# Conditioning vectors formed on VectorE as columns, from weights transposed on the host, and all small parameters in one transfer

## The chip, the cores and the metric

The kernel runs on one core of a Trainium2 chip. The metric is the device time of one execution in microseconds. Before the change it is 1534.72 us, the median of 3 runs (1532.95 to 1536.79).

The engines have short names in the profile: PE is TensorE (matmuls, with PEld its weight loads), DVE VectorE, ACT ScalarE, POOL GpSimd, SP SyncE, whose queue issues nearly all transfers from HBM.

## What is computed

A decoder trunk of two layers on a sequence of 256 rows with 1024 features. Each layer is a token mixer (a Mamba-2 head group beside a gated spatial mixer) and a channel mixer (dense in layer 0, top 2 of 8 experts in layer 1). Six vectors of 1024 numbers per layer modulate it; they come from one conditioning vector c. Cut to what matters here:

```python
cond = jax.nn.silu(c)                                    # (1, 1024)
for i in range(DEPTH):                                   # 2 layers
    mod = (cond @ ada_w[i] + ada_b[i])[:, None, :]       # 1024 x 6144 weights
    sh1, sc1, g1, sh2, sc2, g2 = jnp.split(mod, 6, axis=-1)
    h = rms_norm(x) * (1.0 + sc1) + sh1
    ...                                                  # mixer, w_in (20 units), w_out (8 units)
    x = x + (1.0 + g1) * mix
    h = rms_norm(x) * (1.0 + sc2) + sh2
    ...                                                  # dense or experts
    x = x + (1.0 + g2) * f
```

All weights are float32. A matmul of the large weights is done as three (high times high, low times high, high times low), after each weight unit has been split in two halves.

## The kernel before

**Units.** The large weights pass through a ring `raw` of 6 units of 128 x 2048 (1 MB each). For each unit ScalarE makes the high half (`hi`, L513) and VectorE the low half (`lo`, L1209, raw minus high); the halves lie in two pairs `wh`, `wl`, so unit n+2 is split only when TensorE has done with unit n. TensorE runs three matmuls per tile (L766, L767, L768), 5.6 us or so per unit. SyncE's queue issues the load of a unit when `lo` has freed the slot. Order on each engine is that of the program text; every wait is written out by hand.

**The modulation.** Segment s = 6 * layer + seg of the 12 vectors needs 8 blocks of weights, each 128 x 1024 (512 KB; for the first two segments of layer 0 one 128 x 2048 block holds both). The block k holds rows 128k to 128k+127 of the matrix, one row in a partition. VectorE forms `acc = acc + adaw[k] * cond[:, k]` over the whole width (`ada`, L1218 for k = 0, L1221 after it; for the first two segments L1291 and L1294 on `acc0`). What is left is a sum over the 128 partitions: TensorE takes it with 8 matmuls of one column each, with `acc` as weights and a column of ones moving (`mod_columns`, L835; 16 such products for the first two segments, L869). The profile counts two rows of MATMUL for each such float32 matmul. VectorE then adds the bias out of PSUM (`mod_evac`, L1225; L1305 for the first two). `acc` is one buffer: the k = 0 instruction of the next segment waits for the matmuls of this one (`mod_ps`). The weight blocks go through `adaw`, two buffers; SyncE's load of block k waits until block k-2 is used (`ada_used`), and all that stands behind it in SyncE's queue waits with it.

```python
            def ada(layer, seg, k):
                ...
                if k == 0:
                    dve.wait_ge(mod_ps, SEG * layer + seg)
                    dve.tensor_scalar(acc[:], adaw[:, 0], cond[:, 0:1], None, ALU.mult).then_inc(ada_used, 1)
                else:
                    dve.wait_ge(ada_used, a)
                    dve.scalar_tensor_tensor(acc[:], adaw[:, k % 2], cond[:, k:k + 1], acc[:], ALU.mult, ALU.add).then_inc(ada_used, 1)
```

**Where it stands.** The ten later segments are spread by hand. In layer 0's projection (20 units, i = 0 to 19) one block follows `lo` in each of the units 0 to 7; the column sum stands behind unit 9 on TensorE; blocks of the next segment follow in units 9, 10, 11, 13 and 14, its column sum behind unit 16. In layer 1's projection the units 0 to 3 have a block, then the same pattern from unit 9. The output projection of layer 0 takes the blocks of one segment and a column sum behind its unit 6. The dense part is a loop of 5 iterations, each with six units (gate, up, down, twice), eight blocks, and one column sum after its first down unit; VectorE's `mod_evac` stands behind the `lo` of the gate unit of its second half, ahead of four blocks and three more `lo`. That makes ten column sums.

**The parameters.** The convolution weights, three norm weights and `ada_b` arrive as rows of 128 (six transfers per layer, `load_rows`, L330 and L332), are transposed by TensorE (L863) and copied out of PSUM (L1300, L1301). `c` arrives as 8 rows, is transposed (L859), and ScalarE takes its silu (L536).

## Time and profile before

| | |
|---|---|
| median of 3 runs | 1534.72 us |
| the profiled execution: its time | 1533.22 us |
| its span, first to last instruction | 1531.1 us |
| head, to the first large matmul | 39.9 us |
| layer 0, mixer | to about 277 us |
| dense part, with its 5 iterations of 36.6 us | to about 493 us |
| layer 1, mixer | to about 733 us |
| experts | to the end |

The profile is one execution, so sums are made against its 1533.22 us, of which 2.1 us lie around the span. A row of a timeline gives the start in us from the span's start, the duration, the engine (SPq is SyncE's queue), the line of the kernel, what is written and read, how many instructions are merged (x2), and in square brackets how long the engine had been idle and what ended that. Instructions of VectorE overlap a little at their ends, so the distance of two starts is about 0.09 us less than the duration.

### The profile page before, as it was taken

How to read it: one execution, taken by the hardware profiler on the slowest of the kernel's cores; microseconds unless marked ns; L12 is line 12 of the kernel's file. 1: busy time of each engine (PE TensorE's matmuls, PEld its weight loads, DVE VectorE, ACT ScalarE, POOL GpSimd, SP SyncE). 2: the span in 40 equal slices, each digit the busy share in tenths (PEclk: the TensorE clock that was granted, in tenths of full speed). 3: DMA queues.
4: the chain of work that ended last, by engine and by line, in shares of the span. 5: the costliest groups of instructions: out<-in, count | busy, mean ns of one | idle time of the engine just before them, and what ended most of it. 6: DMA issues, size and time to landing. Idle time of an engine off the chain costs nothing.

```text
span 1531.1 us, 21967 instructions
## 1 busy us (share of the span) xinstructions
PE 1412.7 (92%) x8056; PEld 1201.3 (78%) x8062; DVE 1242.5 (81%) x1292; ACT 954.0 (62%) x949; POOL 69.8 (5%) x63
## 2 busy tenths in 40 slices
PE   2998999999999998989899999999999999999994
PEld 2997878799996997977678777787768877778773
DVE  6798578866667787575798999889998899998996
ACT  2575663433333575564466877668786687766884
POOL 0004210000000004210100000000000000000000
PEclk9899999999999998999999999999999999999997
DMA  9557225677773737223298999899998999998992
GB/s 362 226 215 292 95 108 177 237 268 292 287 276 143 296 115 302 91 77 124 104 351 343 368 382 411 327 344 376 369 413 314 343 370 376 418 345 336 378 412 87
DMA packets 69477, 426.79 MB, mean 279 GB/s; under 512 B 9432, under 2 KB 12048, under 8 KB 23184
## 3 DMA queue, kind: packets, MB, share of 16 engines
q1 hardware_dynamic: 69392, 425.60, 71.8%
q8 instruction: 60, 0.98, 0.2%
q14 instruction: 25, 0.20, 0.0%
HBM read 424.53 MB, written 1.05 MB: 278 GB/s over the span
## 4 chain that ended last, share of the span: by engine, by line
PE 62%; DVE 20%; issue 9%; ACT 6%; DMA 2%; POOL 0%; DVEq 0%; SPq 0%; ACTq 0%
PE bank L766 16%; PE bank L768 16%; PE bank L767 16%; DVE wl L1649 9%; ACT wh L697 3%; PE bank L1089 2%; PE bank L1114 2%; ACT wh L513 2%; PE bank L1115 2%; DMA raw<-in_ada_first 2%; DVE acc L1221 1%; DVE wl L1209 1%; PE bank L835 1%; PE bank L1137 1%; DVE mixed L1643 1%
## 5 line engine op out<-in xcount | busy, mean ns | idle before, releaser
L1649 DVE TENSOR_TENSOR wl<-raw,wh 128x2048 fp32r<-128x2048 f32 x261 | 592.9, 2289 | 55.7 <-ACT wh L697 54.4
L697 ACT ACTIVATE wh<-raw 128x2048 fp32r<-128x2048 f32 x261 | 494.4, 1912 | 71.1 <-PE bank L768 70.5
L1209 DVE TENSOR_TENSOR wl<-raw,wh 128x2048 fp32r<-128x2048 f32 x92 | 211.5, 2301 | 123.2 <-ACT wh L513 123.2
L513 ACT ACTIVATE wh<-raw 128x2048 fp32r<-128x2048 f32 x92 | 175.7, 1913 | 131.4 <-DMA raw<-in_dense_units 53.6
L766 PE MATMUL bank<-wh,hTh 128*128 128x256 f32 x608 | 175.0, 288 | 2.0 <-DVE hTl L1240 2.0
L768 PE MATMUL bank<-wh,hTl 128*128 128x256 f32 x608 | 172.1, 283 | 0.0
L767 PE MATMUL bank<-wl,hTh 128*128 128x256 f32 x608 | 172.1, 283 | 0.0
L766 PE MATMUL bank<-wh,jobh 128*128 128x512 f32 x352 | 144.3, 410 | 10.8 <-issue 6.3
L1114 PE MATMUL bank<-wh,jobs 128*128 128x512 f32 x352 | 144.8, 411 | 9.1 <-DVE wl L1649 7.6
L767 PE MATMUL bank<-wl,jobh 128*128 128x512 f32 x352 | 139.7, 397 | 0.0
L768 PE MATMUL bank<-wh,jobl 128*128 128x512 f32 x352 | 139.7, 397 | 0.0
L1115 PE MATMUL bank<-wl,jobs 128*128 128x512 f32 x352 | 138.3, 393 | 0.0
L766 PE MATMUL bank<-hTh,wh 128*128 128x256 f32 x384 | 117.1, 305 | 6.2 <-DVE hTl L1240 5.2
L766 PEld LDWEIGHTS bank<-wh,hTh 128*128 128x128 f32 x608 | 116.5, 192 | 3.5 <-issue 1.9
L767 PEld LDWEIGHTS bank<-wl,hTh 128*128 128x128 f32 x608 | 116.8, 192 | 0.2
L768 PEld LDWEIGHTS bank<-wh,hTl 128*128 128x128 f32 x608 | 116.7, 192 | 0.0
L767 PE MATMUL bank<-hTl,wh 128*128 128x256 f32 x384 | 113.5, 296 | 0.0
L768 PE MATMUL bank<-hTh,wl 128*128 128x256 f32 x384 | 113.2, 295 | 0.0
L1221 DVE SCALAR_TENSOR_TENSOR acc<-adaw,cond,acc 128x1024 f32<-128x1024 f32 x70 | 97.0, 1386 | 10.1 <-DMA adaw<-in_ada_w 8.6
L1114 PEld LDWEIGHTS bank<-wh,jobs 128*128 128x128 f32 x352 | 66.2, 188 | 32.5 <-DVE wl L1649 20.0
L766 PEld LDWEIGHTS bank<-wh,jobh 128*128 128x128 f32 x352 | 66.9, 190 | 27.0 <-issue 7.1
L766 PEld LDWEIGHTS bank<-hTh,wh 128*128 128x128 f32 x384 | 78.9, 205 | 8.2 <-issue 6.3
(311 smaller groups left out, 2566.9 us busy)
## 6 DMA issues: line engine op xcount, KB each, us to landing
raw<-in_moe_units SPq DMA_DIRECT2D x264, 1024.0 KB, 6.9
raw<-in_win_units SPq DMA_DIRECT2D x40, 1024.0 KB, 8.4
adaw<-in_ada_w SPq DMA_DIRECT2D x80, 512.0 KB, 5.2
raw<-in_dense_units SPq DMA_DIRECT2D x33, 1024.0 KB, 9.6
raw<-in_wout_units SPq DMA_DIRECT2D x16, 1024.0 KB, 4.8
raw<-in_ada_first SPq DMA_DIRECT2D x8, 1024.0 KB, 13.2
x<-in_x SPq DMA_DIRECT2D x2, 512.0 KB, 8.1
wsraw<-in_gmlp_ws SPq DMA_DIRECT2D x2, 512.0 KB, 9.9
```

Of the source, the lines that this page charges most:

```text
L513: act.activation(pair_of(n)[0], raw[:, slot(n)], ACT.Copy).then_inc(hi_done, 1)
L697: act.activation(pair_of(n)[0], raw[:, slot(n)], ACT.Copy).then_inc(hi_done, 1)
L766: pe.matmul(ps, ah, bh, start=(k == 0), stop=False, skip_group_check=True)
L767: pe.matmul(ps, ah, bl, start=False, stop=False, skip_group_check=True)
L768: return pe.matmul(ps, al, bh, start=False, stop=last, skip_group_check=True)
L835: ins = pe.matmul(B[3][:, k:k + 1], acc[:, k * P:k * P + P], ones[:, 0:1], start=True, stop=True, skip_group_check=True)
L1089: pe.matmul(ps, xn[:, t, k * P:k * P + P], pick[:, t, 0:P if big else HALF], start=(t == 0), stop=(t == NT - 1), skip_group_check=True)
L1114: pe.matmul(ps, jobs[:, k0 + k], h[:, k], start=(k0 + k == 0), stop=False, skip_group_check=True)
L1115: ins = pe.matmul(ps, jobs[:, k0 + k], l[:, k], start=False, stop=(k0 + k == KD - 1), skip_group_check=True)
L1209: dve.tensor_tensor(l, raw[:, slot(n)], h.bitcast(F32), ALU.subtract).then_inc(split_done, 1)
L1221: dve.scalar_tensor_tensor(acc[:], adaw[:, k % 2], cond[:, k:k + 1], acc[:], ALU.mult, ALU.add).then_inc(ada_used, 1)
L1649: dve.tensor_tensor(l, raw[:, slot(n)], h.bitcast(F32), ALU.subtract).then_inc(split_done, 1)
```

## The change

The host transposes the modulation's weights: block k of a segment now holds, in partition p, all 1024 inputs of output 128k + p. `c` is loaded into every partition (`condb`, 128 x 1024) and ScalarE takes the silu of all of it. A block then gives 8 finished numbers in a column: VectorE multiplies the block by `condb` and sums along the free axis into `modt[:, k]` in one call. Nothing is left to be summed over partitions, so the column sums on TensorE and the waits around them are gone. The bias is added out of SBUF after k = 7. The twelve transfers of small parameters become one, already in columns, issued second in the queue, and `c`, now 512 KB written, first.

```diff
             def load_ada(layer, seg, k):
                 a = 8 * (SEG * layer + seg - 2) + k
                 if not (isinstance(a, int) and a < 2):
                     sp.wait_ge(ada_used, a - 1)
-                sp.dma_start(adaw[:, k % 2], ada_w[layer, k, bass.ds(seg, 1)].rearrange("s p n -> (s p) n")).then_inc(ada_landed[k % 2], 16)
...
-            sp.dma_start(crows[:], c_in[0].rearrange("(c p) -> c p", p=P)).then_inc(c_landed, 16)
+                sp.dma_start(adaw[:, k % 2], ada_w[bass.ds(SEG * layer + seg, 1), k].rearrange("s p n -> (s p) n")).then_inc(ada_landed[k % 2], 16)
+
+            sp.dma_start(condb[:], c_in[0].partition_broadcast(P)).then_inc(c_landed, 16)
+            sp.dma_start(params_sb[:], params).then_inc(small_landed, 16)
             for k in range(START):
 
                 load(k - START, ada_first[k])
...
-                if k == 5:
-                    for layer in range(LAYERS):
-                        load_rows(layer, True)
-                        load_rows(layer, False)
...
-            act.wait_ge(c_ps, 1)
-            act.activation(cond[:], B[3][:, 0:KD], ACT.Silu).then_inc(cond_ready, 1)
+            act.wait_ge(c_landed, 16)
+            act.activation(condb[:], condb[:], ACT.Silu).then_inc(cond_ready, 1)
...
-            for k in range(2 * KD):
-                ins = pe.matmul(B[3][:, k:k + 1], acc0[:, k * P:k * P + P], ones[:, 0:1], start=True, stop=True, skip_group_check=True)
-            ins.then_inc(mod_ps, 2)
...
                 def spatial(b):
 
                     pe.wait_ge(v_done, layer + 1)
-                    pe.wait_ge(mod_done, (G1, SEG + SC2)[layer] + 1 + (b > 0))
...
-                    if i == 9:
-                        mod_columns((G1, SEG + SC2)[layer])
-                    if i == 16:
-                        pe.wait_ge(gate_done, 4 * layer + 1)
-                        mod_columns((SH2, SEG + G2)[layer])
...
-                    if layer == 0 and i == 6:
-                        mod_columns(SC2)
...
-                            if b == 0:
-                                mod_columns(SEG - 1 + i)
...
                 if k == 0:
-                    dve.wait_ge(mod_ps, SEG * layer + seg)
-                    dve.tensor_scalar(acc[:], adaw[:, 0], cond[:, 0:1], None, ALU.mult).then_inc(ada_used, 1)
-                else:
-                    dve.wait_ge(ada_used, a)
-                    dve.scalar_tensor_tensor(acc[:], adaw[:, k % 2], cond[:, k:k + 1], acc[:], ALU.mult, ALU.add).then_inc(ada_used, 1)
...
+                    dve.wait_ge(mod_done, SEG * layer + seg)
+                dve.tensor_tensor_reduce(adaw[:, k % 2], adaw[:, k % 2], condb[:], 1.0, 0.0, ALU.mult, ALU.add, modt[:, k:k + 1]).then_inc(ada_used, 1)
+                if k == KD - 1:
+                    s = SEG * layer + seg
+                    dve.wait_ge(ada_used, a + 1)
+                    dve.tensor_tensor(mod[:, bass.ds(s, 1)].rearrange("p a k -> p (a k)"), modt[:], abcol[:, bass.ds(s * KD, KD)], ALU.add).then_inc(mod_done, 1)
...
             for k in range(START):
                 dve.wait_ge(landed[k % RING], 16 * (k // RING + 1))
-                if k == 0:
-                    dve.tensor_scalar(acc0[:], raw[:, 0], cond[:, 0:1], None, ALU.mult).then_inc(split_done, 1)
-                else:
-                    dve.wait_ge(split_done, k)
-                    dve.scalar_tensor_tensor(acc0[:], raw[:, k % RING], cond[:, k:k + 1], acc0[:], ALU.mult, ALU.add).then_inc(split_done, 1)
+                for seg in (SH1, SC1):
+                    ins = dve.tensor_tensor_reduce(raw[:, k % RING, seg * D:seg * D + D], raw[:, k % RING, seg * D:seg * D + D], condb[:], 1.0, 0.0, ALU.mult, ALU.add, mod[:, seg, k:k + 1])
+                ins.then_inc(split_done, 1)
...
-                            if b == 1:
-                                mod_evac(SEG - 1 + i)
                             ada(0, SEG - 1 + i + b, 4 * (1 - b))
                             ada(0, SEG - 1 + i + b, 4 * (1 - b) + 1)
```

The diff doesn't tell how one call is issued. On VectorE, in the second half of a dense iteration, from the `lo` of the gate unit (`wl_104`) to that of the up unit (`wl`), the order was:

```order
L1209 TENSOR_TENSOR wl_104<-raw,wh_103 128x2048
L1224 REGISTER_ALU
L1225 ISA
L1225 TENSOR_TENSOR mod<-bank,abcol 128x8
L1215 ISA
L1218 TENSOR_SCALAR acc<-adaw,cond 128x1024
L1220 ISA
L1221 SCALAR_TENSOR_TENSOR acc<-adaw,cond,acc 128x1024
L1207 REGISTER_ALU
L1209 TENSOR_TENSOR wl<-raw,wh 128x2048
```

and is now:

```order
L1159 TENSOR_TENSOR wl_104<-raw,wh_103 128x2048
L1165 ISA
L1167 REGISTER_ALU
L1168 ISA adaw,modt<-adaw,condb 128x1024
L1168 ISA modt 128x1
L1168 ISA adaw,modt<-adaw,condb 128x1024
L1168 ISA modt 128x1
L1157 REGISTER_ALU
L1159 TENSOR_TENSOR wl<-raw,wh 128x2048
```

The step that read PSUM is gone from between the two `lo`, and each block is two instructions: the product with its sum, and one that writes the accumulated column, 128 x 1. Behind k = 7 the addition of the bias follows (L1172). At the head of VectorE's program, from the last two blocks on, the order was

```order
L1294 SCALAR_TENSOR_TENSOR acc_120<-raw,cond,acc_120 128x2048 x2
L1300 COPY pcol<-bank 128x104
L1301 COPY abcol<-bank 128x48
L1300 COPY pcol<-bank 128x104
L1301 COPY abcol<-bank 128x48
L1209 TENSOR_TENSOR wl<-raw,wh 128x2048
L1305 TENSOR_TENSOR mod<-bank,abcol 128x16
```

and is now

```order
L1238 ISA raw,mod<-raw,condb 128x1024
L1238 ISA mod 128x1
L1238 ISA raw,mod<-raw,condb 128x1024
L1238 ISA mod 128x1
L1159 TENSOR_TENSOR wl<-raw,wh 128x2048
L1246 TENSOR_TENSOR mod<-mod,params_sb 128x16
```

of which the first four rows are one block of weights; the one before it has the same four. The copies are gone, and `mod` no longer reads a bank of PSUM.

## Rows read from the trace of the kernel before

**Rows 1.** the page's first part: busy us of each engine, share of the span, instructions

```profile
PE 1412.7 (92%) x8056; PEld 1201.3 (78%) x8062; DVE 1242.5 (81%) x1292; ACT 954.0 (62%) x949; POOL 69.8 (5%) x63
```

**Rows 2.** busy time by stretch: PE, PEld, DVE, ACT, POOL, granted clock, DMA share, GB/s

```profile
16.00:40.00 24.00, 10.96 (x53) 10.12 (x53) 19.34 (x22) 5.08 (x4) 0.00 (x0) 0.81 0.98 378
40.00:125.00 85.00, 83.77 (x670) 83.09 (x670) 71.48 (x108) 51.53 (x70) 7.43 (x4) 0.95 0.56 215
125.00:220.00 95.00, 83.76 (x576) 74.25 (x578) 66.58 (x99) 59.88 (x64) 23.78 (x16) 0.95 0.45 167
...
350.40:387.00 36.60, 36.60 (x266) 34.49 (x266) 25.34 (x19) 13.75 (x11) 0.00 (x0) 1.00 0.74 287
```

**Rows 3.** the tile acc: ns min/median/max, first and last start; who waited

```profile
L835 PE MATMUL bank<-ones,acc x160: 164/250/250, 108.9 to 637.7; 128*128 128x1 f32 x160
L1221 DVE SCALAR_TENSOR_TENSOR acc<-adaw,cond,acc x70: 1272/1282/2924, 65.0 to 617.5; 128x1024 f32<-128x1024 f32 x70
L1218 DVE TENSOR_SCALAR acc<-adaw,cond x10: 742/752/753, 53.6 to 572.2; 128x1024 f32<-128x1024 f32 x10
L1294 DVE SCALAR_TENSOR_TENSOR acc<-raw,cond,acc x7: 2350/2352/2352, 8.6 to 27.9; 128x2048 f32<-128x2048 f32 x7
...
  DVE mod L1225: 25.3, 8
```

**Rows 4.** timeline of the head, 0 to 40 us: start, duration, engine, line, idle before

```profile
13.56 0.19 ACT L521 ACTIVATION_READ_ACCUMULATOR xn<-x 128x1 f32 x1
...
25.45 4.83 DVE L1294 SCALAR_TENSOR_TENSOR acc<-raw,cond,acc 128x2048 f32<-128x2048 f32 x2
...
30.34 6.43 PE L869 MATMUL bank<-ones,acc 128*128 128x1 f32 x32 [2.14 <-DVE acc L1294]
30.42 1.91 ACT L513 ACTIVATE wh<-raw 128x2048 fp32r<-128x2048 f32 x1 [14.99 <-DMA raw<-in_win_units]
...
32.44 2.29 DVE L1209 TENSOR_TENSOR wl<-raw,wh 128x2048 fp32r<-128x2048 f32 x1 [1.57 <-ACT wh L513]
...
36.88 0.17 DVE L1305 TENSOR_TENSOR mod<-bank,abcol 128x16 f32<-128x16 f32 x1 [2.15 <-PE bank L869]
```

**Rows 5.** timeline of VectorE and TensorE in layer 0's projection, units 2 to 6

```profile
70.75 1.28 DVE L1221 SCALAR_TENSOR_TENSOR acc<-adaw,cond,acc 128x1024 f32<-128x1024 f32 x1
...
74.62 2.29 DVE L1209 TENSOR_TENSOR wl<-raw,wh 128x2048 fp32r<-128x2048 f32 x1 [0.20 <-ACT wh L513]
...
89.81 0.35 PE L766 MATMUL bank<-hTh,wh 128*128 128x256 f32 x1 [0.98 <-DVE wl L1209]
```

**Rows 6.** timeline of VectorE and TensorE, units 9 to 17 of layer 0

```profile
116.19 0.74 DVE L1218 TENSOR_SCALAR acc<-adaw,cond 128x1024 f32<-128x1024 f32 x1
...
121.88 5.76 DVE L1221 SCALAR_TENSOR_TENSOR acc<-adaw,cond,acc 128x1024 f32<-128x1024 f32 x2
...
129.49 0.70 PE L967 MATMUL bank<-ident,xbc 128*128 128x128 f32 x4 [4.74 <-DVE dtt L1401]
...
177.71 1.84 PE L835 MATMUL bank<-ones,acc 128*128 128x1 f32 x16
```

**Rows 7.** timeline of SyncE and ScalarE around the first dense weights

```profile
258.12 0.91 SPq L314 DMA_DIRECT2D raw<-in_dense_units  x2
...
266.81 1.92 ACT L513 ACTIVATE wh<-raw 128x2048 fp32r<-128x2048 f32 x1 [8.51 <-DMA raw<-in_dense_units]
...
269.24 1.06 ACT L521 ACTIVATE xn<-x 128x1024 f32<-128x1024 f32 x1 [0.41 <-DVE x L1277]
```

**Rows 8.** timeline of TensorE, ScalarE and VectorE in one dense iteration

```profile
311.65 1.84 PE L835 MATMUL bank<-ones,acc 128*128 128x1 f32 x16
...
311.85 1.91 ACT L513 ACTIVATE wh<-raw 128x2048 fp32r<-128x2048 f32 x1 [2.78 <-PE bank L768]
...
315.89 2.29 DVE L1209 TENSOR_TENSOR wl<-raw,wh 128x2048 fp32r<-128x2048 f32 x1
...
319.09 0.60 PE L1026 MATMUL bank<-ident,actn 128*128 128x128 f32 x4
```

More of the change, by code:

```diff
@@ L119, in hybrid_trunk @@
         adaw, _ = place("adaw", [P, 2, D])
-        acc, _ = place("acc", [P, D])
+        condb, at_condb = place("condb", [P, D])
         x, _ = place("x", [P, NT, D])
@@ L1391, in _ @@
                                                  hv[:, 1].unsqueeze(1).broadcast_to([P, NT, HEADS]), ALU.mult, ALU.mult).then_inc(dA_done, 1)
-                    if i in (9, 16):
-                        mod_evac((G1, SEG + SC2)[layer] + i // 16)
                     for part in early_ada(layer, i):
@@ L1781 @@
     }
[L1782 removed]
+    for name in ("dt_bias", "a_log", "d_skip", "gmlp_ws", "gmlp_bs"):
         laid[name] = a[name]
```

72 lines of the change are left out of this document (17 added, 55 removed).

## The prediction, made before the changed kernel ran

> **What bounds the kernel now.** I first read the busy shares of the page [rows 1]: TensorE 92% of the span, VectorE 81%. An average over stages decides nothing, so I read busy time by stretch next [rows 2]. In a dense iteration (350.4 to 387.0) TensorE is busy 36.60 of 36.60 us and VectorE 25.34: whatever leaves TensorE there shortens the time. In layer 0's projection TensorE has 83.77 of 85 us, but VectorE has 71.48, so both are near the limit. From 125 to 220 us TensorE has 83.76 of 95. The head (16 to 40 us) is bound by HBM: DMA share 0.98 at 378 GB/s. The tile `acc` [rows 3] then shows the operations that go: 160 rows of column matmuls, 70 sums of 1.28 us, 10 of 0.75 us, and 25.3 us in which VectorE stood waiting for TensorE's columns, 8 times. Last I read the timeline at each of the eleven places to see who is late there.
>
> A change under 0.3% (4.6 us) can't be told from none here.
>
> **The price of a block.** The trace has no multiply with a sum along the row. Its nearest row is the old sum itself: two float32 inputs in SBUF, 1024 wide, 1.28 us [rows 3]. The changed order adds a second instruction that writes out the accumulator. ScalarE's instruction of that kind takes 0.19 us [rows 4]; neighbours on VectorE overlap by 0.09 us, so between 0 and 0.2 us would be added. I take 0.15 us. Nothing excludes that the sum itself runs at another rate; the upper end is the row 2048 wide, 2.35 us, twice the columns. So a later block (k above 0) costs 0.15 us more, the k = 0 block 1.28 + 0.15 - 0.75 = 0.7 us more, and the range of the extra cost of any block is 0 to 1.2 us.
>
> **A rule that speaks against it.** The old sum reads two float32 operands from SBUF at 2352 ns for 2048 columns [rows 3], 1.15 ns a column, as fast as the plain subtraction at L1209 (2.29 us, rows 4). The Trainium skill, Vector Engine (DVE) Microarchitecture Reference, section 7, says that the scalar-tensor-tensor form with two sources in SBUF that aren't bf16 halves its throughput, as no read port is left for the accumulator. By that rule the old sum should have been twice as slow, and the trace disagrees; but no row of VectorE uses the accumulator. Were it to hold with it, the time would be that of rival 1, 1581 us, in place of 1523.
>
> **The change, place by place** (against the profiled 1533.2 us).
>
> *Head.* Loads: 0.52 MB for `condb` and 0.16 MB of parameters come ahead of the weights, 0.16 MB of rows go. At 378 GB/s that is 1.4 us later at most; the rows went as small packets, so I take 0.5 us. The silu of 1024 columns costs about the 1.06 us of the square in rows 7, before the first weights land. The first `w_in` unit was split from 30.42 us, its `lo` from 32.44 us [rows 4]; now from 30.9 and 32.9. Per 1 MB unit VectorE needs 2 x 1.35 = 2.7 us against 2.35, still near the rate of arrival, and is done at about 31.3 us, before that `lo`. The 6.43 us of columns that began at 30.34 disappear: `mod` follows `lo` directly, at 32.9 + 2.2 = 35.1 us against 36.88. Gain 1.8, less 0.3 for what VectorE may be late: **-1.5 us** (-2.2 to 0). The parameters' copies (0.6 us) lay beside the wait for the split.
>
> *Layer 0, units 1 to 7.* VectorE is gapless: between the block at 70.75 and the `lo` at 74.62 only 0.20 us are idle, and later TensorE waits 0.98 us for a `lo` [rows 5]. A longer block shows here in full: 7 x 0.15 = **+1.0 us**. Layer 1 has such blocks in units 1 to 3 only: **+0.4 us**.
>
> *Units 9 to 11, in both layers.* The column sum at 108.94 us stands ahead of a place where TensorE sits idle for 4.74 us [rows 6], waiting for VectorE's copy of the decay sums. Between lie four blocks on VectorE, two of which took 5.76 us together while GpSimd was at work. So these 1.84 us of TensorE become idle time: gain nothing. VectorE's chain gets one k = 0 block (+0.7) and three others (+0.45), less the `mod_evac` and the links between blocks (0.3) and a wait of 0.2: **+0.6 us** each, **+1.2 us**.
>
> *The column sums after unit 16.* From 177.71 us [rows 6] TensorE is busy without a gap until the output stage; who waits there waits for TensorE. Gain 1.84 us in each layer; one block stands ahead of a decay step that TensorE waits for (+0.15): **-3.4 us**.
>
> *The output projection of layer 0.* One more column sum leaves, at 261.63 us. But the square of the next norm waits on ScalarE behind the split of the first dense unit; that unit's load was issued at 258.12 and landed at 266.81, and the square started at 269.24, 0.41 us after the split [rows 7]. TensorE 1.84 us earlier would gain at most those 0.41; the load is issued behind SyncE's waits for the blocks, 0.3 us later now: **0 us**. What is late next is the transfer.
>
> *The dense loop.* Per iteration TensorE loses 1.84 us (16 rows at 311.65 [rows 8]). Does anything else take its place? VectorE: 25.34 us + 8 x 0.15 + 0.5, less 0.2 for `mod_evac`, is 26.9 of 34.8. The tightest hand-over is the up unit: its high half starts at 311.85, when the down unit is over; its `lo` starts at 315.89, after `mod_evac` and two blocks that waited for the columns, and ends at 318.18, while TensorE is ready for it at 319.09 + 0.6 = 319.7. Now the two blocks run before 311.65, `lo` starts at 313.85 and ends at 316.1, and TensorE is ready at 317.85. The slack grows from 1.5 to 1.7 us. SyncE's queue, which stood behind those blocks, moves sooner, so loads come earlier. 5 x 1.84 = **-9.2 us**.
>
> *Experts*: untouched, they start earlier.
>
> The sum: -1.5 + 1.0 + 0.4 + 1.2 - 3.4 + 0 - 9.2 = -11.5, so 1521.7 us for an execution like the profiled one. The median stood 1.5 us above it: **1523.2 us**.
>
> The granted clock adds noise: it is 0.95 from 40 to 220 us and 0.81 from 16 to 40 [rows 2], as it falls to half after idle stretches of a few us. The idle time in unit 11 grows and others move; I allow 2 us either way.
>
> **Rivals.**
>
> *1. The sum along the row runs at half rate* (the mechanism of the rule above): 2.35 + 0.15 us a block, 1.2 us more than before. It decides as soon as VectorE's work per unit exceeds TensorE's. Head: 8 units of 5 us instead of 2.4, ready at about 50 us against 36.9: +15. Units 1 to 7: 7 x 1.2 = +8.6; layer 1: +3.7; units 9 to 11: 2 x 5.4 = +10.8; after unit 16: 2 x (1.2 - 1.84) = -1.3; first dense load issued two blocks later: +2.4; dense: 25.3 + 10 = 35.6 us of VectorE in an iteration that must also wait for splits, 38 us: +7. Sum +46, 1581 us. For it: nothing in the trace has used the accumulator. Against it: two float32 sources alone don't slow the old form. Chance 0.12.
>
> *2. The accumulator's read waits for the pipeline*, 0.45 us a block instead of 0.15: +0.3 on 7 + 3 + 8 + 2 blocks that count, +6: 1529 us. Chance 0.11.
>
> *3. The dense loop keeps its pace*, because loads, not TensorE, set it (ScalarE does wait for landings in it), so 9.2 us stay: 1532.4 us. Against it: TensorE has no gap in 36.60 us. Chance 0.07.
>
> **How the numbers follow.** My forecast has 0.70, own range 1518 to 1527 (bounds of the head and the block, 2 us of clock). Range: rivals 2 and 3 are taken in, rival 1 is left out: 1517 to 1533. Faster by over 0.3%: forecast and rival 2, 0.81. Within: rival 3, 0.07. Slower: rival 1, 0.12.
>
> **What would show it.** The block's product at 1.28 us and its read below 0.2 us; `mod` at about 35 us; dense iterations of 34.8 us with TensorE full; the wait in unit 11 at over 6 us in both layers; the first dense load landing near 267 us less what was gained before. I am wrong if the product takes over 1.5 us, if the iteration stays at 36.6, or if TensorE gets new gaps on `lo` in units 1 to 7 of more than 1.5 us in all.

## The result, and the profile after

The changed kernel took **1516.01 us** in the median of four runs (1515.29 to 1517.62), the kernel before, on the same chip, 1535.1 us (1532.95 to 1536.79). The ratio is 0.9875, with a 95% interval of 0.9862 to 0.9889: faster by 19.1 us. The prediction had the sign, but said 1523.2 us with a range from 1517: the time lies one us below it. The profiled execution took 1515.29 us with a span of 1513.4 us, against a span of 1531.1 us before: 17.7 us less, where the sum of the prediction had 11.5 less.

The page's first part: VectorE's busy time has hardly changed (it was 1242.5 us), TensorE has lost 21 us [rows 1].

```profile
PE 1391.6 (92%) x7859; PEld 1181.3 (78%) x7865; DVE 1245.7 (82%) x1392; ACT 954.6 (63%) x949; POOL 72.6 (5%) x63
```

The windows by stretch, with the columns of [rows 2]. The last row is one dense iteration, 34.61 us where it was 36.60. The head is still at the limit of the transfers (393 GB/s), and the granted clock from 125 to 220 us is lower than before (0.91 against 0.95).

```profile
16.00:40.00 24.00, 5.97 (x26) 5.54 (x27) 22.82 (x42) 7.08 (x10) 0.00 (x0) 1.00 0.99 393
40.00:125.00 85.00, 82.67 (x646) 82.05 (x645) 71.01 (x114) 50.97 (x68) 9.63 (x4) 0.94 0.57 217
125.00:220.00 95.00, 84.47 (x561) 74.61 (x561) 65.62 (x104) 60.13 (x64) 23.15 (x16) 0.91 0.45 167
...
332.74:367.35 34.61, 34.61 (x250) 32.70 (x249) 25.66 (x27) 13.45 (x10) 0.00 (x0) 1.00 0.84 327
```

The tile `adaw`, whose rows answer to those of `acc` [rows 3]: the multiply-and-sum (the profile calls it CUSTOM_DVE) takes 1.219 us in the median, the old sum took 1.282. No column matmuls are left, and what VectorE still waits for is the transfer of the blocks, mostly in the dense loop (13.1 us in 14 waits). None of these waits costs time there, as TensorE has no gap in an iteration.

```profile
L1168 DVE CUSTOM_DVE_ANT_0 adaw<-adaw,condb x80: 1209/1219/2924, 51.1 to 604.0; 128x1024 f32<-128x1024 f32 x80
...
  DMA adaw<-in_ada_w: 13.1, 14
```

The tile `modt`: the read of the accumulator, 0.08 us each.

```profile
L1168 DVE DVE_READ_ACCUMULATOR2_ANT modt<- x80: 73/82/88, 52.2 to 605.2; 128x1 f32 x80
```

The timeline of the head, all engines: the last product of the first weights starts at 30.47 us, the low half of the first unit follows ScalarE's split at 32.42, `mod` follows it at once, 2.25 us earlier than the 36.88 of [rows 4], and the first large matmul starts at 37.68.

```profile
30.47 1.22 DVE L1238 CUSTOM_DVE_ANT_0 raw<-raw,condb 128x1024 f32<-128x1024 f32 x1
30.48 1.91 ACT L494 ACTIVATE wh<-raw 128x2048 fp32r<-128x2048 f32 x1 [13.10 <-DMA raw<-in_win_units]
...
32.42 2.29 DVE L1159 TENSOR_TENSOR wl<-raw,wh 128x2048 fp32r<-128x2048 f32 x1 [0.71 <-ACT wh L494]
34.63 0.17 DVE L1246 TENSOR_TENSOR mod<-mod,params_sb 128x16 f32<-128x16 f32 x1
...
37.68 0.55 PE L748 MATMUL bank<-hTh,wh 128*128 128x256 f32 x1 [7.62 <-DVE hTl L1187]
```

Units 2 to 7, VectorE, then TensorE: product and read follow each other at 1.14 us, and the next instruction starts with the read. TensorE's one wait for a low half, at the start of unit 7, is 0.94 us where it was 0.98 [rows 5].

```profile
69.73 1.22 DVE L1168 CUSTOM_DVE_ANT_0 adaw<-adaw,condb 128x1024 f32<-128x1024 f32 x1
70.87 0.08 DVE L1168 DVE_READ_ACCUMULATOR2_ANT modt<- 128x1 f32 x1
...
88.76 0.36 PE L748 MATMUL bank<-hTh,wh 128*128 128x256 f32 x1 [0.94 <-DVE wl L1159]
```

Units 9 to 11, VectorE, then TensorE: the first block (k = 0) takes 1.23 us in place of 0.74, those beside GpSimd still 2.9 us. The idle time before the transposes of unit 11 is 3.69 us, not 4.74 [rows 6], and a new one of 1.39 us has come up before the decay sums, where the column sum of unit 9 used to be.

```profile
115.07 1.23 DVE L1168 CUSTOM_DVE_ANT_0 adaw<-adaw,condb 128x1024 f32<-128x1024 f32 x1
...
121.25 2.92 DVE L1168 CUSTOM_DVE_ANT_0 adaw<-adaw,condb 128x1024 f32<-128x1024 f32 x1
...
115.20 0.62 PE L904 MATMUL bank<-dtt,upper 128*128 128x16 f32 x4 [1.39 <-DVE dtt L1331]
...
128.86 1.11 PE L926 MATMUL bank<-ident,xbc 128*128 128x128 f32 x4 [3.69 <-DVE dtt L1340]
```

Around the first dense weights, SyncE's queue, then ScalarE: issued 257.79, split at 265.20 (it was 266.81). The norm takes two squares, one for each half of the 256 rows, and the dense layer starts behind the second; they are at 267.38 and 270.91, the first was at 269.24 [rows 7]. The last line is the second square of the kernel before, which stood at 272.77.

```profile
257.79 0.91 SPq L310 DMA_DIRECT2D raw<-in_dense_units  x2
...
265.20 1.92 ACT L494 ACTIVATE wh<-raw 128x2048 fp32r<-128x2048 f32 x1 [6.93 <-DMA raw<-in_dense_units]
...
267.38 1.06 ACT L502 ACTIVATE xn<-x 128x1024 f32<-128x1024 f32 x1 [0.17 <-DVE x L1224]
...
270.91 1.06 ACT L502 ACTIVATE xn<-x 128x1024 f32<-128x1024 f32 x1 [2.06 <-DVE x L1224]
...
272.77 1.06 ACT L521 ACTIVATE xn<-x 128x1024 f32<-128x1024 f32 x1 [2.06 <-DVE x L1277]
```

### The profile page after: what moved, and what is told of

It is laid out like the page before. It is cut to its first block, busy times and chain, and to the rows that moved or that the text cites. A ratio compares the mean times of both kernels' runs of the same rounds, so it can differ in the third digit from the quotient of the medians.

```text
span 1513.4 us, 21570 instructions
## 1 busy us (share of the span) xinstructions
PE 1391.6 (92%) x7859; PEld 1181.3 (78%) x7865; DVE 1245.7 (82%) x1392; ACT 954.6 (63%) x949; POOL 72.6 (5%) x63
## 4 chain that ended last, share of the span: by engine, by line
PE 61%; DVE 22%; issue 8%; ACT 6%; DMA 2%; POOL 0%; SPq 0%; DVEq 0%; ACTq 0%
PE bank L748 17%; PE bank L749 16%; PE bank L750 16%; DVE wl L1584 9%; DVE wl L1159 3%; ACT wh L679 3%; PE bank L1039 2%; ACT wh L494 2%; PE bank L1064 2%; DVE adaw L1168 2%; PE bank L1065 2%; PE bank L1087 1%; DMA raw<-in_win_units 1%; DVE mixed L1578 1%; DMA raw<-in_ada_first 1%
## 5 line engine op out<-in xcount | busy, mean ns | idle before, releaser
L1168 DVE CUSTOM_DVE_ANT_0 adaw<-adaw,condb 128x1024 f32<-128x1024 f32 x80 | 105.1, 1325 | 13.3 <-DMA adaw<-in_ada_w 13.1
```

The source lines that it names most:

```text
L1168: dve.tensor_tensor_reduce(adaw[:, k % 2], adaw[:, k % 2], condb[:], 1.0, 0.0, ALU.mult, ALU.add, modt[:, k:k + 1]).then_inc(ada_used, 1)
```

## The experiments

All of them but `again_before` start from the changed kernel. A total here carries a noise larger than most of the terms: 29 timed runs of the kernel before lay between 1529.7 and 1538.2 us. So for each edit the distance between two instructions of its own stage is what decides, and the total is told beside it.

### What a block costs

`nosum`, the accumulator left out of the later blocks, so that the ten later vectors are not formed:

```diff
-dve.tensor_tensor_reduce(adaw[:, k % 2], adaw[:, k % 2], condb[:], 1.0, 0.0, ALU.mult, ALU.add, modt[:, k:k + 1]).then_inc(ada_used, 1)
+dve.scalar_tensor_tensor(adaw[:, k % 2], adaw[:, k % 2], 1.0, condb[:], ALU.mult, ALU.mult).then_inc(ada_used, 1)
```

> The changed kernel with the multiply-and-sum of all 80 later blocks replaced by a plain product of the same two operands that writes the same tile and leaves the accumulator out, so the sums of the modulation are left out of the result. It prices the accumulator. Theory (sum and read are nearly free): products of 1.21 us against 1.22, and the time within 2 us of the changed kernel's, 1514 to 1517. Rival (the read's 0.08 us counts in each block where VectorE sets the time): 80 x 0.08 in VectorE, at most 20 of them on the path, 1.6 us faster with the gain in units 1 to 7.

Its products, in the tile `adaw`:

```profile
L1169 DVE SCALAR_TENSOR_TENSOR adaw<-adaw,condb x80: 1212/1219/2922, 52.2 to 602.9; 128x1024 f32<-128x1024 f32 x80
```

TensorE's waits in units 7 and 11 of layer 0 in the same run:

```profile
88.35 0.36 PE L749 MATMUL bank<-hTh,wh 128*128 128x256 f32 x1 [0.93 <-DVE wl L1160]
...
128.44 0.66 PE L927 MATMUL bank<-ident,xbc 128*128 128x128 f32 x4 [3.60 <-DVE dtt L1341]
```

The products are as long without the accumulator as with it, 1.219 us in the median of both. From the wait in unit 7 to the transposes of unit 11 there are 40.09 us; the changed kernel has 128.86 - 88.76 = 40.10. So the accumulator and its read cost nothing on the path, not even where VectorE sets the time. The total, 1518.6 us (ratio 0.9882, 0.9857 to 0.9907), is 2.6 us above the changed kernel's, outside the 1514 to 1517 expected; its profile has two stretches at half clock in the experts where the changed kernel has none (below). The rival of the expectation, 1.6 us from the reads, did not show.

`double`, each block of units 1 to 7 of layer 0 made twice:

```diff
+if twice:
+    dve.tensor_tensor_reduce(diag[:].rearrange("p k n -> p (k n)"), adaw[:, k % 2], condb[:], 1.0, 0.0, ALU.mult, ALU.add, spare[:, k:k + 1])
 dve.tensor_tensor_reduce(adaw[:, k % 2], adaw[:, k % 2], condb[:], ...)
```

> The changed kernel with the block's multiply-and-sum made twice in units 1 to 7 of layer 0 (the first result goes unused), 7 x 1.15 = 8.1 us of VectorE. The prediction held that VectorE is gapless there and that any longer block shows in full. By it: units 1 to 7 end 8 us later than in the changed kernel, 1524 us. Rival (TensorE's own work hides part of it, as VectorE has some slack per unit): under 5 us in these units, below 1521.

Set side by side by ScalarE's instructions, whose 876 activations are the same in every kernel, `double` stands even with the changed kernel up to 71 us (+0.1 us), then falls back: +1.0 at 77, +2.0 at 83, +3.1 at 89, +5.7 at 95, and +6.6 from unit 11 on. TensorE's waits for low halves in it, at the starts of units 4, 5, 6 and 7, of which the changed kernel has the last alone (0.94 us):

```profile
71.21 0.36 PE L749 MATMUL bank<-hTh,wh 128*128 128x256 f32 x1 [0.67 <-DVE wl L1160]
...
78.08 0.35 PE L749 MATMUL bank<-hTh,wh 128*128 128x256 f32 x1 [0.89 <-DVE wl L1160]
...
84.96 0.36 PE L749 MATMUL bank<-hTh,wh 128*128 128x256 f32 x1 [0.89 <-DVE wl L1160]
...
93.03 0.55 PE L749 MATMUL bank<-hTh,wh 128*128 128x256 f32 x1 [2.09 <-DVE wl L1160]
```

In the program's order the block of unit i stands behind the `lo` of unit i + 2, so one extra product lies ahead of the wait in unit 4, and four lie ahead of that in unit 7. The matmul at 93.03 us comes 4.27 us later than its like in the changed kernel (88.76), with 4 x 1.15 = 4.6 us of extra work ahead of it: the first four products show nearly in full. Behind this wait the clock fell to half (from 92.7 us), so the step to +5.7 holds about 1.4 us of clock. In unit 11, where VectorE sets the time, all seven have cost 6.6 of 8.05 us. The 1.4 us that were hidden are for the most part the idle times that VectorE has in the changed kernel ahead of the `lo` of units 5, 9 and 10: 0.30, 0.09 and 0.81 us (at 73.64, 97.95 and 104.76). So the theory (8 us in full) missed by these 1.4 us, and the rival (under 5 us, as slack hides part of each block) does not hold: VectorE is close to gapless here. The 7 x 0.15 us of the prediction would have met the same idle times; how much of them would have been hidden no run shows. The total rose by 10 us (1526.3, ratio 0.9941, 0.9922 to 0.9961), and in its profile the experts, which the edit doesn't touch, are 5.8 us longer (below).

### The dense loop

`sums_dense` puts the work of the column sums back, without any wait; `sums_dense_wait` adds VectorE's wait for it (its sums count `cols_done` up):

```diff
+            def dummy_columns():
+
+                for k in range(KD):
+                    pe.matmul(B[3][:, k:k + 1], ident[:], ones[:, 0:1], start=True, stop=True, skip_group_check=True)
...
                             deep(n + 2, i, actTh, actTl, 0, NT, False, False)
+                            if b == 0:
+                                dummy_columns()
```

```diff
                             lo(n, i)
+                            if b == 1:
+                                dve.wait_ge(cols_done, i + 1)
                             ada(0, SEG - 1 + i + b, 4 * (1 - b))
```

> The changed kernel with eight one-column float32 matmuls put back into each dense iteration (on constants, without a wait), 5 x 1.84 = 9.2 us of TensorE. Theory: they cost all of it, 1525.2 us (1524 to 1527), an iteration of 36.6 us. Rival (what made the loop shorter was that the waits of VectorE for the columns went, not TensorE's work): under 4 us, 1516 to 1520.

> As sums_dense (eight one-column matmuls in each dense iteration), and VectorE waits for them before the first two blocks of the second half, as it waited for the column sums in the kernel before. sums_dense had iterations of 36.21 us against 36.4 to 36.7 in the kernel before and 34.61 in the changed one. Theory: the missing 0.3 us per iteration is this wait, which makes the later blocks and the low half late: 36.5. Rival (it is something else, as the wait has slack): 36.2.

One iteration of each, by windows; first `sums_dense`:

```profile
345.04:381.25 36.21, 36.21 (x265) 34.30 (x264) 25.92 (x27) 13.45 (x10) 0.00 (x0) 1.00 0.79 297
```

and `sums_dense_wait`, with the wait itself (7.00 us of idle VectorE ahead of the first block of the second half):

```profile
333.78:370.18 36.40, 36.40 (x266) 34.33 (x265) 25.34 (x28) 13.73 (x10) 0.00 (x0) 1.00 0.76 289
```

```profile
311.18 1.23 DVE L1177 CUSTOM_DVE_ANT_0 adaw<-adaw,condb 128x1024 f32<-128x1024 f32 x1 [7.00 <-PE bank L816]
```

One iteration of the kernel before, in its second profile (`again_before`):

```profile
339.76:376.16 36.40, 36.40 (x267) 34.48 (x265) 25.67 (x20) 13.69 (x10) 0.00 (x0) 1.00 0.75 295
```

The iteration is 34.61 us in the changed kernel, 36.21 with the sums, and 36.40 with sums and wait. TensorE's sums are worth 1.60 us an iteration, not 1.84: a group is busy for 1.84, but overlaps its neighbours. The wait is worth 0.19, where the expectation had 0.3. That is all: in its second profile the kernel before has 36.4 us in every iteration, just what sums and wait together give. In its first profile the iterations went from 36.7 down to 36.4 (36.60 in the row of [rows 2]), so what is above 36.40 there belongs to that execution and not to the kernel. The rival that only the waits counted does not hold. Together the five iterations gained 9.65 us in the first pair of profiles and 8.9 in the second. The totals went to 1528.3 (0.9961, 0.9948 to 0.9973) and 1528.3 us (0.9948, 0.9928 to 0.9968), that is 3 us above the 1525.2 expected of the first; its loop alone cost 8.0.

### The output projection of layer 0

`sums_proj` puts one column sum back behind unit 6, `late_load` holds the first dense load back:

```diff
                         broadcast_gate(2 * layer)
+                    if layer == 0 and i == 6:
+                        dummy_columns()
```

```diff
+                    sp.wait_ge(split_done, START + first_wout[0] + WOUT)
                     load(dense0, dense_unit(0, 0))
```

> The changed kernel with eight one-column matmuls (on constants, no wait) put back behind unit 6 of layer 0's output projection, 1.84 us of TensorE. The prediction held this place to be hidden by the transfer of the first dense unit. If TensorE set the time: 1.8 us slower, 1517.8. If the transfer sets it, and what was gained is its earlier landing: 0 to 0.4 us slower, 1516.0 to 1516.4. With 5 rounds the difference is at the edge of what can be told, the profile's distance from the last projection matmul to the first dense matmul decides.

> The changed kernel with the load of the first two dense units held back until VectorE has split the last projection unit, from 257.8 to about 260.5 us. In the changed kernel the norm's square starts 0.17 us after ScalarE would be free of the first dense split, so both sides (the load and TensorE's end of the projection) are tied. Theory: the landing moves with the issue, from 265.2 to 267.5 or 268, and with it the start of the dense layer, +2.2 to 2.8 us. Rival (the transfer is not what the norm waits for): under 0.5 us.

ScalarE in `sums_proj`: the split of the last projection unit, of the first dense unit, and the norm's square:

```profile
255.84 1.92 ACT L494 ACTIVATE wh<-raw 128x2048 fp32r<-128x2048 f32 x1 [3.58 <-PE bank L750]
...
265.37 1.92 ACT L494 ACTIVATE wh<-raw 128x2048 fp32r<-128x2048 f32 x1 [7.60 <-DMA raw<-in_dense_units]
...
268.68 1.06 ACT L502 ACTIVATE xn<-x 128x1024 f32<-128x1024 f32 x1 [1.30 <-DVE x L1231]
```

From the first to the last of these are 12.84 us; in the changed kernel (267.38 - 256.35) they are 11.03, and in the kernel before 269.24 - 256.39 = 12.85. So one sum on constants gives back all of 1.81 us, and with it the whole distance of before, although the dense weights landed early (265.37) in this run. In it the square waits 1.30 us for `x`, which TensorE's last matmul lets go. TensorE set the time, not the transfer. The second profiles of both kernels have the same distances, 11.03 and 12.85 us.

SyncE's issue and ScalarE's rows in `late_load`:

```profile
259.98 1.08 SPq L310 DMA_DIRECT2D raw<-in_dense_units  x2
...
255.71 1.92 ACT L495 ACTIVATE wh<-raw 128x2048 fp32r<-128x2048 f32 x1 [3.57 <-PE bank L751]
266.74 1.91 ACT L495 ACTIVATE wh<-raw 128x2048 fp32r<-128x2048 f32 x1 [9.11 <-DMA raw<-in_dense_units]
...
271.80 1.06 ACT L503 ACTIVATE xn<-x 128x1024 f32<-128x1024 f32 x1 [1.69 <-DVE x L1225]
```

Against the split of the last projection unit, the issue is 2.8 us later than in the changed kernel (4.27 against 1.44), the landing 2.2 us later (11.03 against 8.85), and the second square, behind which the dense layer starts, 1.5 us later (16.09 against 14.56). The expectation of 2.2 to 2.8 us missed: some 0.7 us of the landing are hidden. In the three runs in which the split held the first square up, the second came a fixed time behind the split: 5.06 us here (266.74 to 271.80), 5.06 in `nosum` (264.69 to 269.75) and 5.06 in `sums_proj1` (265.20 to 270.26). In the kernel before it came 5.96 us behind it (266.81 to 272.77), in the changed kernel 5.71. So the transfer had 0.9 us to spare before and 0.65 after; the second square waited 2.06 us for `x`, and so for TensorE, in both. It landed earlier in the changed kernel though it was issued only 0.33 us earlier: 7.4 us from issue to split against 8.7. Why the transfer was faster wasn't isolated; with the same code at this place the changed kernel's variants had from 6.8 (`sums_9_16`) to 8.0 us (`sums_proj1`), the second profile of the kernel before 8.3. (Totals: 1521.2 us, ratio 0.9910, 0.9891 to 0.9929, for `sums_proj`; 1518.0, 0.9881, 0.9861 to 0.9900, for `late_load`. The first is 5 us above the changed kernel for an edit that costs 1.8; the experts of its profile are 4.9 us longer, see below.)

### Behind units 9 and 16

```diff
+                    if i in (9, 16):
+                        if i == 16:
+                            pe.wait_ge(gate_done, 4 * layer + 1)
+                        dummy_columns()
```

> The changed kernel with eight one-column matmuls (1.84 us) put back behind units 9 and 16 of both input projections. Prediction's own terms: behind unit 9 they cost nothing, as TensorE sits idle in unit 11 (3.69 us, which shrinks by 1.8); behind unit 16 each costs 1.84 us, since nobody has slack there. So +3.7 us, 1518.2 to 1520, apart from half-clock stretches that come or go. Rival (both places count, since the idle of unit 11 starts from a wait on VectorE that is itself behind a TensorE sum in unit 10): +7.4 us, 1522 to 1524.

TensorE's waits in units 7 and 11, in `sums_9_16`:

```profile
87.22 0.36 PE L748 MATMUL bank<-hTh,wh 128*128 128x256 f32 x1 [0.94 <-DVE wl L1168]
...
127.30 1.11 PE L931 MATMUL bank<-ident,xbc 128*128 128x128 f32 x4 [5.14 <-DVE dtt L1349]
```

From one to the other 40.08 us, as in the changed kernel (40.10): the sum behind unit 9 costs nothing, since VectorE's chain sets the start of the transposes. The wait in unit 11 did not shrink by 1.8 us, as expected, but grew from 3.69 to 5.14: with the sum in its old place the gap of 1.39 us in unit 10 and the fall of the clock behind it are gone, and TensorE comes sooner to a start that does not move. In the kernel before the distance was 129.49 - 89.81 = 39.68, so the blocks' extra length on this chain costs 0.42 us, where the prediction had 0.6. Behind unit 16 ScalarE's instructions fall back by 1.87 us in layer 0 and by 1.80 in layer 1: the prediction's 1.84. The total was 1524.1 us (0.9918, 0.9897 to 0.9939), 8 us above the changed kernel, where the two places of unit 16 account for 3.7 and the experts, longer in its profile though untouched, for 5.5.

`warm` puts matmuls on zeros into the two gaps:

```diff
                     if i == 10:
+                        keep_busy(3, 6)
                         pe.wait_ge(dA_done, layer + 1)
...
                     if i == 11:
+                        keep_busy(3, 16)
                         pe.wait_ge(acs_done, layer + 1)
```

> The changed kernel with TensorE kept at work in the two gaps of units 10 and 11 in both layers: 6 and 16 matmuls on zeros (0.21 us each at 2.4 GHz, 1.3 and 3.4 us) ahead of the waits that leave it idle for 1.39 and 3.69 us. Theory: the half-clock stretches at 116.8 and 127.0 (10.2 us together), which follow those gaps, vanish, and each 3.41 us of them is worth 1.7 us where TensorE sets the time: up to 5 us in layer 0, 1.7 to 3.4 in layer 1 (560.5, 574.2), so 1509 to 1513. Rival (VectorE and ScalarE set the pace there, so a faster TensorE only waits): 1515 to 1517, with idle stretches that grow by what the clock gives.

The granted clock over units 10 to 12 of layer 0, in `warm` and then in the changed kernel:

```profile
112.00:140.00 28.00, 26.11 (x196) 22.43 (x195) 23.21 (x34) 16.86 (x17) 13.46 (x5) 1.00 0.72 281
```

```profile
113.00:141.00 28.00, 22.91 (x155) 22.03 (x155) 20.95 (x29) 15.05 (x16) 13.33 (x5) 0.82 0.73 280
```

TensorE's wait in unit 11, in `warm` (the one in unit 7 ends at 87.73):

```profile
127.82 0.66 PE L927 MATMUL bank<-ident,xbc 128*128 128x128 f32 x4 [1.81 <-DVE dtt L1341]
```

The clock stays full (1.00 against 0.82) through the stretch where the changed kernel loses it. The transposes start no earlier, 40.09 us after the wait in unit 7, as VectorE sets that; what the clock gives comes behind them, and up to the dense layer `warm` is 3.3 us ahead (1.0 of it came in unit 1, in which the edit changes nothing). Then the lead goes: 3.1 us at 493, where this run has a stretch at half clock that the changed kernel has not, and 3.0 and 3.1 us in the experts. In layer 1 it wins 3.0 us again in between. The median is 1516.2 us (0.987, 0.9849 to 0.9891), no faster than the changed kernel: it lies in the band of the rival, which describes units 10 and 11 rightly (a faster TensorE waits there, 1.81 us in spite of the added matmuls). The theory's clock stretches did vanish, but its 3 to 7 us did not last to the end.

### The head

`params_late` issues the small parameters behind the eight first weight loads:

```diff
-sp.dma_start(params_sb[:], params).then_inc(small_landed, 16)
...
 for k in range(START):
     load(k - START, ada_first[k])
...
+sp.dma_start(params_sb[:], params).then_inc(small_landed, 16)
...
-act.wait_ge(small_landed, 16)
```

> The changed kernel with the 0.16 MB of small parameters issued behind the eight first weight loads in place of ahead of them. Theory (the head is bound by the bytes that stand ahead of the last weight): the last of them lands 0.4 us earlier (0.16 MB at 378 GB/s), but the first unit of w_in comes behind the parameters either way, and mod follows its low half: the first large matmul moves by under 0.1 us. Rival (VectorE's last product is what mod waits for): 0.4 us earlier. Neither can be told by the total; the head's timeline tells.

VectorE, then ScalarE, in the head of `params_late`:

```profile
30.37 1.22 DVE L1237 CUSTOM_DVE_ANT_0 raw<-raw,condb 128x1024 f32<-128x1024 f32 x1
...
34.91 0.17 DVE L1245 TENSOR_TENSOR mod<-mod,params_sb 128x16 f32<-128x16 f32 x1
...
30.75 1.91 ACT L494 ACTIVATE wh<-raw 128x2048 fp32r<-128x2048 f32 x1 [13.50 <-DMA raw<-in_win_units]
```

The last product is 0.1 us earlier (30.37 against 30.47), the first `w_in` unit 0.27 later, and `mod` 0.28 later (34.91). The first large matmul came 0.28 us later too (37.96), so the 0.4 us gain of the rival did not come, and the theory's "under 0.1 us" missed too. `mod` follows the landing of the first `w_in` unit through split and low half, as the theory said; VectorE's last product does not set it. Why that unit was split 0.27 us later wasn't isolated. (1517.3 us, ratio 0.9889, 0.9864 to 0.9913: not told from the changed kernel.)

### The experts, whose code did not change

In the first two profiles the experts took 4.9 us less in the changed kernel. Three runs aimed at this: both kernels again as they are, and `sums_proj1`, in which the sum sits in the output projection of layer 1, just ahead of the experts:

```diff
+                    if layer == 1 and i == 6:
+                        dummy_columns()
```

> The kernel before, unchanged, profiled a second time, to see which stretches at the half clock belong to the program and which to the execution. Theory (clock placement): most of the 3.41 us stretches at granted 0.5 sit where they sat (129.8, 211.8, 508.7, 604.3, 624.8) but one or more of those in the experts (744.2, 959.3, 1147.0) move or vanish, and the time from the end of the dense layer to the end of the span changes by 1.7 us for each; span 1528 to 1533. Rival (the program fixes them): the same list to within 1 us of place, span within 0.5 us of 1531.1.

> The changed kernel, unchanged, profiled a second time. Theory (clock placement): the stages that the change does not touch differ from the first profile by 1.7 us for each half-clock stretch more or fewer, the expert stage among them (it was 4.6 us shorter than before although its code is the same), span 1511 to 1516. Rival (the change makes the experts faster): the expert stage has the same length as in the first profile, within 0.5 us, and the same stretches.

> The changed kernel with eight one-column matmuls (1.84 us) put into the output projection of layer 1, so that the router and the experts, whose code is the same, start 1.84 us later. Theory (clock placement): +1.8 us in the projection, and the expert stage behind it changes as well although nothing in it did, by 1.7 us for each 3.41 us stretch at the half clock that comes or goes: between 0 and 5 us longer than in the changed kernel, 1518 to 1523. Rival (the experts' gain belongs to the change): expert stage as in the changed kernel within 0.5 us, 1517.8.

At each of the two turns of the loop in the expert stage TensorE is idle for 2.8 to 4.1 us in every kernel (5.2 once). TensorE's first matmul after each, in the kernel before:

```profile
958.60 0.49 PE L766 MATMUL bank<-wh,jobh 128*128 128x512 f32 x1 [2.97 <-issue]
...
1148.48 0.79 PE L766 MATMUL bank<-wh,jobh 128*128 128x512 f32 x1 [3.30 <-issue]
```

and in the changed kernel:

```profile
944.12 0.49 PE L748 MATMUL bank<-wh,jobh 128*128 128x512 f32 x1 [2.87 <-issue]
...
1131.94 0.49 PE L748 MATMUL bank<-wh,jobh 128*128 128x512 f32 x1 [2.86 <-issue]
```

The windows around these places, before, then after; the granted clock behind the gaps is not the same:

```profile
955.00:965.00 10.00, 7.03 (x25) 5.26 (x24) 6.90 (x8) 6.71 (x6) 0.00 (x0) 0.83 0.91 358
1144.00:1156.00 12.00, 8.70 (x29) 6.51 (x28) 7.49 (x9) 6.95 (x7) 0.00 (x0) 0.72 0.95 357
```

```profile
940.00:950.00 10.00, 7.13 (x33) 5.49 (x31) 7.94 (x9) 7.15 (x7) 0.00 (x0) 1.00 0.96 374
1128.00:1140.00 12.00, 9.14 (x41) 7.14 (x40) 9.94 (x11) 9.14 (x9) 0.00 (x0) 1.00 0.89 345
```

The length of the gap alone doesn't decide: in `params_late` the clock stayed full behind this one, longer than the 2.97 us of the kernel before, where it fell, and it fell behind the next, of 2.91 us.

```profile
944.77 0.49 PE L747 MATMUL bank<-wh,jobh 128*128 128x512 f32 x1 [3.24 <-issue]
```

Over all fourteen profiles, of the 19 such gaps between 2.77 and 3.24 us ten had a fall behind them and nine had not; all nine gaps of 3.30 us and more had one.

All fourteen profiles run the same code there. From the 379th to the 859th of ScalarE's 876 activations, which spans it (us from the profile's start, length, and how many stretches at half clock the record holds inside, where they begin):

```
kernel             start   length   half-clock stretches
after              783.8   690.8    none
sums_dense         795.1   691.0    none
again_after        783.3   691.2    none
sums_proj1         784.6   692.7    945
params_late        784.0   692.8    1134
again_before       800.5   693.3    961
nosum              783.5   695.4    945, 1136
before             798.1   695.6    959, 1147
sums_proj          788.7   695.7    950, 1141
sums_9_16          788.7   696.3    950, 1137
late_load          787.3   696.4    950, 1137
double             790.2   696.6    953, 1141
warm               780.7   697.0    940, 1131
sums_dense_wait    793.3   697.2    953, 1144
```

The length goes with the clock: about 691 us without a half-clock stretch, 693 with one, 695.4 to 697.2 with two. It does not follow the change: `sums_dense` has the short stage, most of the kernels that carry the whole change have the long one. For `sums_proj1` the projection rose by 1.8 us, and the stage by 1.9, its median 1517.9 us (0.9891, 0.9867 to 0.9916), which the rival's 1517.8 fits as well, so that the stage decides and not the total. So the rival of these runs, that the experts' gain belongs to the change, does not hold. But what it expected of `again_after` came true where the theory missed: the expert stage had the same length within 0.5 us (691.2 against 690.8), and the second profile of the changed kernel repeated the list of the first nearly place by place (span 1512.9), while the kernel before lost one of its two (span 1532.3).

## Why the prediction was right and wrong

By its own steps, each at the places that the experiments measured (us, first pair of profiles; the clock's share is what is left over):

```
step                                    predicted   measured
head (mod 36.88 -> 34.63)                  -1.5       -2.3
layer 0, units 1 to 7                      +1.0        0
layer 1, units 1 to 3                      +0.4        0
units 9 to 11, both layers                 +1.2       +0.8
after unit 16, both layers                 -3.4       -3.7
output projection of layer 0                0         -1.8
dense loop                                 -9.2       -9.7
sum                                       -11.5      -16.7
the clock, all stages                     +-2         -1.0
profiled                                  -11.5      -17.7
```

The second pair of profiles bears the large steps out: head 2.0 us, the stretch behind unit 16 of layer 0 1.7, output projection 1.8, dense loop 8.9, units 1 to 7 nothing.

**The price of a block** is the first step that failed. It was put at 0.15 us above the old sum, from ScalarE's read of its accumulator (0.19 us, [rows 4]). Product and read start 1.14 us apart and the next instruction starts with the read, 0.08 us long; the old sum held VectorE for about 1.2. The extra price is nothing: the lower end of the bounds. The kernel before and the changed one stay 1.0 us apart from 59 to 106 us, all through these blocks. This failure adds up to 1.4 us (1.0 and 0.4). The other half of the step, that a longer block shows here in full, held for most of it: 6.6 of the 8.05 us of `double` showed, and idle times of VectorE that the prediction had not listed, 0.81 us the largest, hid the rest. On the chain of units 9 to 11 the sign and most of the size held (0.42 against 0.6 us each), since there the k = 0 block does cost 0.5 us more.

**The rule that spoke against the change**: the products of two float32 tiles in SBUF with the accumulator on take 1.219 us for 1024 columns, 1.19 ns a column, and the plain products of `nosum` take the same 1.219 without it. The Trainium skill, Vector Engine (DVE) Microarchitecture Reference, section 7, has the scalar-tensor-tensor form with two sources in SBUF that aren't bf16 at half throughput. By that rule the products of `nosum`, which have this form, would run at half the rate of VectorE's other passes over float32 tiles (the subtraction of 2048 columns takes 2.29 us), and the trace disagrees. The changed kernel's own instruction appears in the profile under another name, CUSTOM_DVE, so whether the rule means it is open; it isn't slowed either. Rival 1 fell with that, and rival 2 too (a read of 0.08 us, not 0.45). Rival 1 also had a slip in its sum, without effect: ready at about 50 us against 36.9 is +13, not +15. Rival 3 fell by the iteration of 34.61 us.

**The output projection** is the second step that failed, and the largest: "0 us, what is late next is the transfer". TensorE's sum removed there was worth its full 1.8 us. Two things were wrong. The step read the margin at the first square, 0.41 us [rows 7]; but the dense layer starts behind the second, which waited 2.06 us for `x` and so for TensorE, and there the transfer had 0.9 us to spare. And it took the time from issue to landing (8.7 us) as fixed; it was 7.4. With 8.7 us kept, the second square would by the 5.06 us of the experiments have come 1.2 us earlier than before (an estimate: 1.44 + 8.69 + 5.06 = 15.19 us behind the last projection split, against 16.38), so the first error accounts for about two thirds, the faster transfer for the rest.

**The head** was right in its mechanism: `mod` follows the low half, and VectorE keeps up. Two sizes were off: the larger loads ahead of the weights did not delay the first `w_in` unit (split at 30.48, predicted 30.9), and the 0.3 us put aside for VectorE were not needed. `params_late` shows that nothing was left to gain there.

**The column sums**: the claims that the one behind unit 9 is hidden and those behind unit 16 are not were both confirmed. The statement that the wait in unit 11 would rise above 6 us was wrong: it fell to 3.69, as another gap of 1.39 us opened ahead of unit 10's sums and the clock behind it fell, so that TensorE came later to its wait. With the sum back in place (`sums_9_16`) it is 5.14 us.

**The dense loop** gained 1.60 us by the sums and 0.19 by the wait in each iteration. The prediction had 1.84 for the sums and nothing for the wait: the total of 9.2 was right within 0.5 us (9.65 and 8.9 in the two pairs of profiles) by two errors that nearly cancel, and that is luck.

**The clock** was given 2 us either way, which was too narrow for one execution. What the first pair of profiles leaves over, place by place, and what is put down to the clock, is +1.2 in unit 1, +0.7 after unit 11, +1.7 after unit 16, -1.5 and -0.8 in layer 1, +0.8 around the first expert units, -4.9 in the experts and +1.5 at the end (ScalarE's instructions side by side, less the steps above). They sum to about -1 (-1.3 by these rounded figures). That the medians differ by 19.1 us and not 16.7 is within this noise, but what of it is the clock was not measured: an average over executions of each kernel's stretches would be needed. Both profiles of the changed kernel have the short expert stage and most of its variants have the long one, so some of the 19.1 us may be no work of the change.

The time missed the range by one us because its lower end rested on 0 us for the projection and on a block that costs something. With these two steps and the chain of units 9 to 11 sized as measured, the forecast would have been 1523.2 - 1.8 - 1.4 - 0.4 = 1519.6 us, inside the range. The head's 0.8 and the other terms' 0.8 bring it to 1518.0; the last 2 us to the time are not accounted for by any step, and the clock moves more than that.

## What to carry to other kernels

Where two things end a wait within half a us of each other, price the edit for both; look for the later wait behind which the next stage really starts; and do not take the time from issue to landing of a transfer as fixed when the traffic around it moves. "This engine has no gap" has to be read over all units of a stretch, not between two rows; a redundant copy of the work, as in `double`, measures the slack directly, if each delay is put to the copies that stand ahead of it. Before a remainder is called unexplained, look at a second profile of the same kernel: the dense iteration of 36.6 us was 36.4 there. Where a stage whose code is untouched changes its length, compare the granted clock at its idle gaps before giving the gain to the edit, and judge small edits by distances inside their own stage.

## What the runs showed of the hardware

- VectorE's multiply with a sum along the row ran as fast as the plain product of the same operands (1.219 us for 128x1024 float32), and its accumulator's read took 0.08 us.
- Eight one-column float32 matmuls (16 records, 1.84 us busy) cost 1.60 us in the dense loop and 1.8 to 1.9 in the output projection and behind unit 16.
- Behind the same idle places in the experts, of 2.77 to 3.24 us, TensorE's clock stayed at 2.4 GHz nine times and fell to 1.2 GHz ten times; the stage took 1.7 to 2.3 us more with one fall, 4.4 to 6.2 with two. With matmuls on zeros in the gaps of 1.39 and 3.69 us of units 10 and 11, which left 1.81 us idle, the clock stayed at 2.4 GHz behind them.
- At the start of unit 0 of the changed kernel, from 37.7 to 41.7 us, the matmuls ran at the lower rate (0.41 us for 256 columns, 0.28 later), although the clock record of that execution shows the full clock there (1.00 from 38 to 41 us): the two do not always agree, and it is the matmuls' durations that the time follows.
- The load of the first two dense units took 6.8 to 8.7 us from issue to the split of the first, at the same place in kernels whose code there is the same or nearly so.
